# Squaring the MLP activations on other engines, in a one-layer hybrid decoder step on eight cores

## The chip, the cores and the metric

The kernel runs on the 8 cores of one Trainium2 chip. The metric is the device time in microseconds (us) of the slowest core, the median of several executions. Each core has five engines with queues of their own that meet only at semaphores: TensorE (PE), VectorE (DVE), ScalarE (ACT), GpSimd (POOL) and SyncE (SP), which here only starts transfers.

## The reference

One step of a one-layer decoder with model width 1024: 512 tokens of a prompt, and 8 sequences of 8 new tokens with a cache of 2048. A mixer (latent attention beside a state-space part) is followed by an output projection, a residual addition, the MLP, a second residual addition and a final norm. The change is in the part from the first residual on:

```
def rmsnorm(x, g):
    xf = xf * lax.rsqrt(jnp.mean(xf * xf, axis=-1, keepdims=True) + EPS)
    return (xf * g)

def sq_relu_mlp(x, g, w_up, w_down):
    u = jax.nn.relu(jnp.einsum('bld,df->blf', rmsnorm(x, g), w_up))
    return jnp.einsum('blf,fd->bld', u * u, w_down)

xp = xp + sq_relu_mlp(xp, norm_mlp[l], w_up[l], w_down[l])
y_prompt = rmsnorm(xp, norm_final)
```

The hidden width is 4096. All is float32. The norm's factor is one number per token (call it r). Since r is positive, relu(r·v) = r·relu(v), and the square of it is r²·relu(v)².

## The kernel before

Each core owns 64 prompt tokens and one sequence of 8 new ones, 72 tokens (`NO`). All large products are made of three fp32r products: an operand is split into a high part and a low part (the rest), and high×high, high×low and low×high are added in PSUM.

The weights of the output projection (8 units), the up projection (32 units) and the down projection (32 units) come in one stream of DMAs from SP. A unit is a weight tile of 128×1024, half a megabyte; a DMA brings two units (1 MB) into one of 7 slots in SBUF. A slot is loaded again when TensorE has finished both of its old units. For each unit j:

- ScalarE copies the raw weights to a high part `uhi` (`unit_high`, L518), in one of 6 buffers; it waits for the slot and for TensorE to finish unit j − 6.
- VectorE, or GpSimd for every fourth unit (`on_pool`: j % 4 == 3), subtracts `uhi` from the raw weights and writes `low` over them (L1063 and L476).
- TensorE runs 6 matmuls with 512 moving columns (`product`, L1299 to L1301): two column halves, three products each.

In the up projection four units make one block of 512 hidden columns, for 72 tokens, in one PSUM bank; there are 8 blocks (m = 0 to 7) and four banks in turn. A block of the up projection then goes this way:

1. VectorE reads the bank, takes the maximum with 0, multiplies by r and writes `ru` (L1193). It does so in its queue after `low` of the unit at place 4m + 8 of the up and down units, and first waits for the block's last matmul.
2. GpSimd multiplies `ru` by itself and writes `us` (L484), in its queue right after its `low` of place 4m + 7.
3. TensorE transposes `us` into another bank (`hidden_turned`, L1642), after block m + 1 (block 0: after the first unit of block 2; block 7: after the fourth unit of the down projection). These transposes are in TensorE's own queue, so everything behind them waits too.
4. ScalarE copies the bank to `hidH` (L778) and VectorE subtracts to get `hidL` (L1199), both in their queues after unit 4m + 13.

Then the down projection uses `hidH` and `hidL` as the stationary operands, adds 32 units up in two banks, and VectorE adds them to the residual `xt` (L1147), multiplies by the final gain (L1210), and scales by the final norm's factor.

The factor r comes from: squares of the first residual with their sums on ScalarE (L755), the sum of two halves on VectorE (`summed`, L1153), a root with the mean and epsilon on ScalarE (`root`, L760), and a reciprocal on VectorE (`inverse_root`, L1159). The same three functions serve the final norm. The order of the work on each engine is written out by hand; there is no planner.

Of the kernel before, what the change touches and what calls it, by code (L numbers as in the profile page):

```python
# [5 lines left out]
D = 1024  # L17
# [6 lines left out]
NO = OWN + TS  # L24
# [13 lines left out]
EPS = 1e-6  # L38
# [7 lines left out]
S_UP = S_OUT + KT  # L46
# [13 lines left out]
UP_BANK = (0, 1, 4, 5)  # L60
J_UP, J_DOWN, N_UNIT = KT, KT + 32, KT + 64
# [33 lines left out]
def build(nc, win_d, str_d, x_d, xo_d, xt_d, gf_d, kv_d, kr_d, pt_d, sub_d, h0_d, sc_d, wuq_d, wuk_d, wuv_d, vec_d, con_d,  # L95
          y_o, c_o, kr_o, sp_o, ss_o, cn_o):
    f32, f32r, i32 = mybir.dt.float32, mybir.dt.float32r, mybir.dt.int32
    ALU, ACT, AX = mybir.AluOpType, mybir.ActivationFunctionType, mybir.AxisListType
    ctx = ExitStack()
    with ctx:  # L100
# [52 lines left out]
        small = new("small", [P, 32])  # L153
# [80 lines left out]
        ru = [at(f"ru{i}", [NO, 512], pad_o + 2048 * i) for i in range(2)]  # L234
        us = [at(f"us{i}", [NO, 512], pad_o + 4096 + 2048 * i) for i in range(2)]
# [22 lines left out]
        xt, gf, yt = (at(n, [NO, D], c_at + 4096 * i) for i, n in enumerate(("xt", "gf", "yt")))  # L258
# [37 lines left out]
        def half(ap, n):  # L296
            return ap[:, HD * n:HD * n + HD]
# [71 lines left out]
        def _(pool):  # L369
# [21 lines left out]
            for k in range(1, 4):  # L391
                pool.wait_ge(sem("x_squared"), k + 1)
                m = pool.tensor_tensor(sqx[:, 0, :], sqx[:, 0, :], sqx[:, k, :], ALU.add)
# [79 lines left out]
            for j in range(3, N_UNIT, 4):  # L473
                pool.wait_ge(sem("hi_ready"), j + 1)
                s, b, _ = unit(j)
                pool.tensor_tensor(lows[s][:, b, :], slots[s][:, b, :, :].rearrange("p k n -> p (k n)"),  # L476
                                   uhi[j % N_HIGH][:].bitcast(f32), ALU.subtract).then_inc(sem("lo_pool"), 1)
                m = (j - J_UP - 7) // 4
                if 0 <= m < 8:
                    pool.wait_ge(sem("up_relu"), m + 1)  # L480
                    if m >= 2:

                        pool.wait_ge(sem("hid_tr"), m - 1)
                    pool.tensor_tensor(us[m % 2][:], ru[m % 2][:], ru[m % 2][:], ALU.mult).then_inc(sem("up_squared"), 1)  # L484

        @block.scalar
        def _(act):
# [19 lines left out]
            def unit_high(j):  # L507

                s, b, uses = unit(j)
                act.wait_ge(sem(f"slot_arrived{s}"), 16 * uses)  # L510
                if j >= N_HIGH:

                    act.wait_ge(sem("blocks_done"), S_OUT + j - N_HIGH + 1)
                elif j >= 4:
                    act.wait_ge(sem("olat_mm"), 2)
                else:
                    act.wait_ge(sem("h_mm"), 1)
                act.activation(uhi[j % N_HIGH][:], slots[s][:, b, :, :].rearrange("p k n -> p (k n)"), ACT.Copy  # L518
                               ).then_inc(sem("hi_ready"), 1)
# [94 lines left out]
            for n in range(2):  # L614
                m = act.activation(kr3[RP * n:RP * n + RP, :], krR[0:RP, 0:TP], ACT.Copy)
            m.then_inc(sem("att_high"), 1)
            act.wait_ge(sem("qr_ready"), 1)
            for n in (0, 2):
                m = act.activation(q3[RP * n:RP * n + RP, :], qrP[:].rearrange("p h n -> p (h n)"), ACT.Copy)
# [135 lines left out]
                act.activation(half(sq2, h % 2), half(xt, h % 2), ACT.Square, accum_out=small[0:NO, 20 + h % 2:21 + h % 2]  # L755
                               ).then_inc(sem("res_squared"), 1)

            def root(n):
                act.wait_ge(sem("res_summed"), n + 1)
                act.activation(small[0:NO, 22:23], small[0:NO, 22:23], ACT.Sqrt, bias=eps[0:NO], scale=1.0 / D  # L760
                               ).then_inc(sem("res_root"), 1)

            unit_high(10)
            turned_high(0)
# [3 lines left out]
            unit_high(12)  # L768
            squared(1)
            unit_high(13)  # L770
            root(0)
            for j in range(J_UP + 6, N_UNIT):
                unit_high(j)
                m = (j - J_UP - 13) // 4
                if (j - J_UP) % 4 == 1 and 0 <= m < 8:

                    act.wait_ge(sem("hid_tr"), m + 1)
                    act.activation(hidH[:, 4 * m:4 * m + 4, :],  # L778
                                   bank(6 + m % 2)[:, 0:4 * NO].rearrange("p (a n) -> p a n", a=4), ACT.Copy
                                   ).then_inc(sem("hid_high"), 1)  # L780
            squared(2)
            squared(3)
            root(1)
            act.wait_ge(sem("scale_ready"), 2)
            act.wait_ge(sem("y_gained"), 2)
            link(act.activation(half(yt, 1), half(yt, 1), ACT.Copy, scale=small[0:NO, 25:26]))
# [3 lines left out]
        def _(dve):  # L790
# [155 lines left out]
            for h in range(H):  # L946
                rows = slice(RP * (h % 4), RP * (h % 4) + RP)
                dve.tensor_copy(qrP[:, h, :], tq[0][rows, h // 4, 0:OWN])
                m = dve.tensor_copy(qrD[:, h, :], tq[0][rows, h // 4, OWN:NO])
# [4 lines left out]
            for a in range(4):  # L954
                m = dve.tensor_copy(qpb[RP * a:RP * a + RP, a, :], qrD[:].rearrange("p h n -> p (h n)"))
# [74 lines left out]
            for g in range(2):  # L1030
                m = dve.tensor_tensor(gs[:, 4 * g:4 * g + 4, :], gs[:, 4 * g:4 * g + 4, :], each(cbs[:, g, :], 4), ALU.mult)
# [9 lines left out]
            for j in range(4):  # L1041
                own = xc[:, j, PRIOR:T]
                m = dve.scalar_tensor_tensor(own, own, vec[:, V_D + j:V_D + j + 1], ysm[:, j, :], ALU.mult, ALU.add)
# [100 lines left out]

            def residual(h):

                dve.tensor_tensor(half(xt, h % 2), half(xt, h % 2), bank(2 + h % 2)[0:NO, :], ALU.add  # L1147
                                  ).then_inc(sem("res_ready"), 1)

            def summed(n):  # L1150

                dve.wait_ge(sem("res_squared"), 2 * n + 2)
                dve.tensor_tensor(small[0:NO, 22:23], small[0:NO, 20:21], small[0:NO, 21:22], ALU.add  # L1153
                                  ).then_inc(sem("res_summed"), 1)

            def inverse_root(n):

                dve.wait_ge(sem("res_root"), n + 1)
                dve.reciprocal(small[0:NO, 24 + n:25 + n], small[0:NO, 22:23]).then_inc(sem("scale_ready"), 1)  # L1159

            def gained(h):

# [14 lines left out]
            low(10)  # L1177
            gained(1)
            low(12)
            summed(0)  # L1180
            low(13)
            inverse_root(0)
            for j in range(J_UP + 6, N_UNIT):
                low(j)
                m = (j - J_UP - 8) // 4
                if (j - J_UP) % 4 == 0 and 0 <= m < 8:

                    dve.wait_ge(sem("blocks_done"), S_UP + 4 * m + 4)
                    if m == 0:
                        dve.wait_ge(sem("scale_ready"), 1)  # L1190
                    if m >= 2:
                        dve.wait_ge(sem("up_squared"), m - 1)
                    dve.tensor_scalar(ru[m % 2][:], bank(UP_BANK[m % 4])[0:NO, :], 0.0, small[0:NO, 24:25], ALU.max, ALU.mult  # L1193
                                      ).then_inc(sem("up_relu"), 1)
                m = (j - J_UP - 13) // 4
                if (j - J_UP) % 4 == 1 and 0 <= m < 8:

                    dve.wait_ge(sem("hid_high"), m + 1)
                    dve.tensor_tensor(hidL[:, 4 * m:4 * m + 4, :],  # L1199
                                      bank(6 + m % 2)[:, 0:4 * NO].rearrange("p (a n) -> p a n", a=4),  # L1200
                                      hidH[:, 4 * m:4 * m + 4, :].bitcast(f32), ALU.subtract).then_inc(sem("hid_split"), 1)
            for h in range(2):
                if h == 0:
                    dve.wait_ge(sem("half_done"), 2)
                else:
                    dve.wait_ge(sem("blocks_done"), N_STREAM)
                residual(2 + h)

                dve.wait_ge(sem("res_ready"), h + 3)
                dve.tensor_tensor(half(yt, h), half(xt, h), half(gf, h), ALU.mult).then_inc(sem("y_gained"), 1)  # L1210
            summed(1)
            inverse_root(1)
            dve.wait_ge(sem("y_gained"), 1)
            dve.wait_ge(sem("scale_ready"), 2)
            dve.tensor_scalar(half(yt, 0), half(yt, 0), small[0:NO, 25:26], None, ALU.mult).then_inc(sem("y_ready"), 1)
# [2 lines left out]
        def _(pe):  # L1218
# [426 lines left out]
            for m_ in range(8):  # L1645
                if m_ >= 4:

                    pe.wait_ge(sem("up_relu"), m_ - 3)
                for i in range(4):
                    if m_ == 0 and i % 2 == 0:  # L1650
                        pe.wait_ge(sem("x2_split"), i // 2 + 1)
                    for n in range(2):
                        k = 2 * i + n
                        product(J_UP + 4 * m_ + i, n, xg2H[:, k, :], xg2L[:, k, :], bank(UP_BANK[m_ % 4])[0:NO, :],
                                start=k == 0, stop=k == KT - 1, done=n == 1)
                    if m_ == 0 and i == 0:
                        residual_turned(1)
                    if m_ == 2 and i == 0:
                        hidden_turned(0)
                if m_ >= 2:  # L1660
                    hidden_turned(m_ - 1)
# [146 lines left out]
```

## Time and profile before

| | |
|---|---|
| median of 3 runs | 295.06 us (294.61 to 295.73) |
| span of the profiled execution, slowest core | 290.9 us |
| spans of the eight cores | 284.7 to 290.9 us |
| its own time beside the span | not on the page; the median is 4.2 us above the span |
| busy TensorE, VectorE, ScalarE, GpSimd | 256.8, 205.9, 161.1, 128.0 us |
| up and down projection, TensorE | about 176 to 284 us |

The span runs from the first to the last instruction of one core. The busy time of an engine also contains what an instruction spends held up after it has started. A matmul's end is modelled, so matmuls overlap in the list; the distance between their starts tells the pace. Line numbers are those of the kernel before.

### The profile page before, as it was taken

The page shows a single profiled execution, that of the slowest core. Times are in us where ns is not written, and L with a number is a line of the kernel's source. Part 1 is how long each engine was busy: PE and PEld are TensorE (multiplying, and loading weights), DVE is VectorE, ACT ScalarE, POOL GpSimd, SP SyncE. Part 2 cuts the span into 40 slices and gives each one's busy share as a digit, 9 for nine tenths or more (in the row PEclk, how much of TensorE's full clock was granted, in tenths as well). Part 3 has the DMA queues.
Part 4 walks back from the last instruction along what each step waited for, and adds up shares of the span by engine and source line. Part 5 has one row for each costly group of instructions (what it writes and reads, how often), then busy time and mean ns, then how long its engine had stood idle before and what let it go on. Part 6 is the DMA issues. An engine that isn't in the chain of part 4 may idle for free.

```text
span 290.9 us, 4009 instructions; the slowest of 8 cores (284.7 to 290.9 us)
## 1 busy us (share of the span) xinstructions
PE 256.8 (88%) x1532; PEld 197.9 (68%) x1532; DVE 205.9 (71%) x291; ACT 161.1 (55%) x238; POOL 128.0 (44%) x96
## 2 busy tenths in 40 slices
PE   7499997999599999998979998589679939999991
PEld 2499997899499988877958654355346526666660
DVE  0657829999987766637978668938936963887934
ACT  2594194832444138744816849447527726777713
POOL 3046332613310513306750324797765794346440
PEclk9789999999989999758999999979959968999999
DMA  5998974704000499920114739958957975999601
GB/s 121 290 327 246 301 292 151 251 0 158 0 0 2 150 279 310 344 117 0 39 35 144 224 130 341 326 217 311 296 159 261 323 241 164 341 315 314 238 0 41
DMA packets 10533, 56.74 MB, mean 195 GB/s; under 512 B 2122, under 2 KB 2122, under 8 KB 5074
## 3 DMA queue, kind: packets, MB, share of 16 engines
q1 hardware_dynamic: 9142, 52.72, 54.9%
q0 software_dynamic: 224, 2.36, 2.5%
q10 hardware_dynamic: 1148, 1.41, 1.7%
q8 instruction: 12, 0.20, 0.3%
q14 instruction: 7, 0.06, 0.1%
HBM read 55.55 MB, written 0.93 MB: 194 GB/s over the span
## 4 chain that ended last, share of the span: by engine, by line
PE 61%; DVE 14%; POOL 8%; DMA 7%; issue 5%; ACT 4%; SPq 1%; DVEq 0%; ACTq 0%
PE pair L1299 10%; PE pair L1301 9%; PE pair L1300 9%; PE pair L1231 8%; POOL us L484 8%; DMA wraw<-in_win 4%; DMA xw<-in_x 3%; PE pair L1287 2%; DVE cacc L874 2%; PE pair L1320 1%; PE pair L1503 1%; PE pair L1642 1%; PE pair L1443 1%; DVE low L1063 1%; DVE rk L911 1%
## 5 line engine op out<-in xcount | busy, mean ns | idle before, releaser
L1063 DVE TENSOR_TENSOR low<-slot,uhi 128x1024 fp32r<-128x1024 f32 x54 | 80.7, 1518 | 21.4 <-ACT uhi L518 21.2
L518 ACT ACTIVATE uhi<-slot 128x1024 fp32r<-128x1024 f32 x72 | 75.3, 1057 | 26.8 <-PE pair L1301 25.8
L476 POOL TENSOR_TENSOR low<-slot,uhi 128x1024 fp32r<-128x1024 f32 x18 | 47.3, 2626 | 49.1 <-ACT uhi L518 49.1
L1231 PE MATMUL pair<-xh,whi 128*128 128x260 f32 x128 | 37.6, 294 | 0.0
L1231 PE MATMUL pair<-xl,whi 128*128 128x260 f32 x128 | 36.8, 287 | 0.0
L1231 PE MATMUL pair<-xh,wlo 128*128 128x260 f32 x128 | 36.7, 287 | 0.0
L484 POOL TENSOR_TENSOR us<-ru 72x512 f32<-72x512 f32 x8 | 29.8, 3720 | 9.1 <-DVE ru L1193 9.1
L1299 PE MATMUL pair<-uhi,xg2H 128*72 128x512 f32 x64 | 27.2, 426 | 1.2 <-DVE xg2L L1168 1.1
L1301 PE MATMUL pair<-uhi,xg2L 128*72 128x512 f32 x64 | 26.9, 420 | 0.0
L1300 PE MATMUL pair<-low,xg2H 128*72 128x512 f32 x64 | 26.8, 418 | 0.0
L1299 PE MATMUL pair<-uhi,hidH 128*72 128x512 f32 x64 | 26.0, 406 | 0.0
L1301 PE MATMUL pair<-uhi,hidL 128*72 128x512 f32 x64 | 25.9, 404 | 0.0
L1300 PE MATMUL pair<-low,hidH 128*72 128x512 f32 x64 | 25.8, 403 | 0.0
L1231 PEld LDWEIGHTS pair<-xh,whi 128*128 128x128 f32 x128 | 25.0, 195 | 0.1
L1231 PEld LDWEIGHTS pair<-xl,whi 128*128 128x128 f32 x128 | 24.9, 194 | 0.0
L1231 PEld LDWEIGHTS pair<-xh,wlo 128*128 128x128 f32 x128 | 24.7, 193 | 0.0
L379 POOL TENSOR_TENSOR wlo<-wraw,whi 128x1024 fp32r<-128x1024 f32 x6 | 14.3, 2382 | 13.5 <-ACT whi L505 13.5
L1287 PE MATMUL pair<-xg,slot 128*128 128x72 f32 (+1 forms) x144 | 16.4, 275 | 0.0
L1287 PEld LDWEIGHTS pair<-xg,slot 128*128 128x128 f32 x144 | 16.2, 192 | 0.2 <-issue 0.2
L469 POOL TENSOR_TENSOR ckvL<-ckv,ckvH 128x512 fp32r<-128x512 f32 x8 | 11.2, 1409 | 10.9 <-PE pair L1529 10.9
L1642 PE MATMUL pair<-con,us 72*128 72x72 f32 x32 | 4.1, 260 | 13.1 <-POOL us L484 13.1
L1299 PEld LDWEIGHTS pair<-uhi,xg2H 128*72 128x72 f32 x64 | 9.8, 154 | 7.8 <-DVE xg2L L1168 2.2
(317 smaller groups left out, 514.5 us busy)
## 6 DMA issues: line engine op xcount, KB each, us to landing
slot<-in_str SPq DMA_DIRECT2D x40, 1024.0 KB, 7.7
wraw<-in_win SPq DMA_DIRECT2D x8, 512.0 KB, 7.6
xw<-in_x SPq DMA_DIRECT2D x4, 520.0 KB, 10.7
wuq<-in_wuq SPq DMA_DIRECT2D x1, 1152.0 KB, 14.2
con<-in_con SPq DMA_DIRECT2D x1, 524.0 KB
wuk<-in_wuk SPq DMA_DIRECT2D x1, 512.0 KB, 9.4
wuv<-in_wuv SPq DMA_DIRECT2D x1, 512.0 KB, 4.3
slot<-in_str SPq DMA_DIRECT2D x1, 512.0 KB, 8.1
```

Source lines behind the costliest of these rows:

```text
L379: pool.tensor_tensor(wlo[g % 3][:], wraw[g % 3][:], whi[g % 3][:].bitcast(f32), ALU.subtract).then_inc(sem("w_split"), 1)
L469: pool.tensor_tensor(ckvL[:, 2 * q:2 * q + 2, :], ckv[:, 2 * q:2 * q + 2, :], ckvH[q][:].bitcast(f32), ALU.subtract).then_inc(sem("ckv_spl ...
L476: pool.tensor_tensor(lows[s][:, b, :], slots[s][:, b, :, :].rearrange("p k n -> p (k n)"), uhi[j % N_HIGH][:].bitcast(f32), ALU.subtract). ...
L484: pool.tensor_tensor(us[m % 2][:], ru[m % 2][:], ru[m % 2][:], ALU.mult).then_inc(sem("up_squared"), 1)
L518: act.activation(uhi[j % N_HIGH][:], slots[s][:, b, :, :].rearrange("p k n -> p (k n)"), ACT.Copy).then_inc(sem("hi_ready"), 1)
L1063: dve.tensor_tensor(lows[s][:, b, :], slots[s][:, b, :, :].rearrange("p k n -> p (k n)"), uhi[j % N_HIGH][:].bitcast(f32), ALU.subtract).t ...
L1231: m = pe.matmul(pair[u][:, h, 0:HALF], a[g % 3][:, k, :], b[:, k, h * HALF:(h + 1) * HALF], start=k == 0 and q == 0, stop=k == KT - 1 and ...
L1287: m = pe.matmul(out, slots[s][:, b % 2, k, :], rhs(k), start=start and n == 0, stop=stop and n == KT - 1)
L1299: pe.matmul(out, aH, wH, start=start, stop=False)
L1300: pe.matmul(out, aH, wL, start=False, stop=False)
L1301: m = pe.matmul(out, aL, wH, start=False, stop=stop)
L1642: m = pe.transpose(bank(6 + m_ % 2)[:, NO * k:NO * k + NO], us[m_ % 2][:, P * k:P * k + P], ident[0:NO, 0:NO])
```

## The change

GpSimd no longer squares. ScalarE gets `rectified(m)`: it reads the block from PSUM, takes Relu and writes `ru`, without the factor r, in its queue after `unit_high` of place 4m + 8. VectorE then reads the same bank again, takes the maximum with 0, multiplies by `ru` and writes `us`, at the place where it wrote `ru` before. r² = 1 / (mean + epsilon) is made on VectorE alone (three linked instructions, no root) and is applied in the second residual addition. The wait of TensorE before it overwrites a bank is now for the square.

```diff
-                m = (j - J_UP - 7) // 4
-                if 0 <= m < 8:
-                    pool.wait_ge(sem("up_relu"), m + 1)
-                    if m >= 2:
-                        pool.wait_ge(sem("hid_tr"), m - 1)
-                    pool.tensor_tensor(us[m % 2][:], ru[m % 2][:], ru[m % 2][:], ALU.mult).then_inc(sem("up_squared"), 1)
...
+            def rectified(m):
+                act.wait_ge(sem("blocks_done"), S_UP + 4 * m + 4)
+                if m >= 2:
+                    act.wait_ge(sem("up_squared"), m - 1)
+                act.activation(ru[m % 2][:], bank(UP_BANK[m % 4])[0:NO, :], ACT.Relu).then_inc(sem("up_relu"), 1)
...
-            root(0)
             for j in range(J_UP + 6, N_UNIT):
                 unit_high(j)
+                m = (j - J_UP - 8) // 4
+                if (j - J_UP) % 4 == 0 and 0 <= m < 8:
+                    rectified(m)
...
+            def scaled_residual(h):
+                dve.scalar_tensor_tensor(half(xt, h), bank(2 + h)[0:NO, :], small[0:NO, 24:25], half(xt, h), ALU.mult, ALU.add
+                                         ).then_inc(sem("res_ready"), 1)
+            def inverse_mean_square():
+                dve.wait_ge(sem("res_squared"), 2)
+                link(dve.tensor_tensor(small[0:NO, 23:24], small[0:NO, 20:21], small[0:NO, 21:22], ALU.add))
+                link(dve.tensor_scalar(small[0:NO, 23:24], small[0:NO, 23:24], 1.0 / D, EPS, ALU.mult, ALU.add))
+                dve.reciprocal(small[0:NO, 24:25], small[0:NO, 23:24]).then_inc(sem("scale_ready"), 1)
...
-                    dve.wait_ge(sem("blocks_done"), S_UP + 4 * m + 4)
-                    if m == 0:
-                        dve.wait_ge(sem("scale_ready"), 1)
+                    dve.wait_ge(sem("up_relu"), m + 1)
                     if m >= 2:
-                        dve.wait_ge(sem("up_squared"), m - 1)
-                    dve.tensor_scalar(ru[m % 2][:], bank(UP_BANK[m % 4])[0:NO, :], 0.0, small[0:NO, 24:25], ALU.max, ALU.mult
-                                      ).then_inc(sem("up_relu"), 1)
+                        dve.wait_ge(sem("hid_tr"), m - 1)
+                    dve.scalar_tensor_tensor(us[m % 2][:], bank(UP_BANK[m % 4])[0:NO, :], 0.0, ru[m % 2][:],
+                                             ALU.max, ALU.mult).then_inc(sem("up_squared"), 1)
...
-                residual(2 + h)
+                if h == 0:
+                    dve.wait_ge(sem("scale_ready"), 1)
+                scaled_residual(h)
...
-                    pe.wait_ge(sem("up_relu"), m_ - 3)
+                    pe.wait_ge(sem("up_squared"), m_ - 3)
```

## Rows read from the trace of the kernel before

**Rows 1.** The page, busy us (share of the span) xinstructions:

```profile
PE 256.8 (88%) x1532; PEld 197.9 (68%) x1532; DVE 205.9 (71%) x291; ACT 161.1 (55%) x238; POOL 128.0 (44%) x96
```

**Rows 2.** Costliest groups of the page: busy us, mean ns, idle before:

```profile
L484 POOL TENSOR_TENSOR us<-ru 72x512 f32<-72x512 f32 x8 | 29.8, 3720 | 9.1 <-DVE ru L1193 9.1
```

**Rows 3.** Waits, 176 to 281 us: us in total, times, longest:

```profile
ACT uhi L518 <- PE pair L1301: 23.4, 48, 2.2
PE pair L1642 <- POOL us L484: 13.1, 4, 4.5
```

**Rows 4.** Window 214 to 220 us, engines' busy us (instructions), PEclk, DMA, GB/s:

```profile
214.00:220.00 6.00, 6.00 (x19) 3.38 (x18) 1.40 (x2) 2.13 (x3) 2.17 (x3) 0.62 0.52 176
```

**Rows 5.** The chain of waits: start us, us, what:

```profile
192.24 0.43 PE pair L1299
...
197.58 0.23 PE pair L1301
...
283.57 0.70 DVE xt L1147
```

**Rows 6.** GpSimd's timeline: start us, us, instruction, idle before it:

```profile
172.86 2.89 POOL L476 TENSOR_TENSOR low<-slot,uhi 128x1024 fp32r<-128x1024 f32 x1 [7.07 <-ACT uhi L518]
...
201.84 2.39 POOL L476 TENSOR_TENSOR low<-slot,uhi 128x1024 fp32r<-128x1024 f32 x1
206.06 6.38 POOL L484 TENSOR_TENSOR us<-ru 72x512 f32<-72x512 f32 x1 [1.82 <-DVE ru L1193]
...
214.73 1.03 POOL L484 TENSOR_TENSOR us<-ru 72x512 f32<-72x512 f32 x1
```

**Rows 7.** VectorE's timeline:

```profile
173.69 0.46 DVE L1165 TENSOR_TENSOR xg<-pair,vec 128x288 f32<-128x288 f32 x1 [0.19 <-PE pair L1624]
174.66 1.41 DVE L1168 TENSOR_TENSOR xg2L<-xg,xg2H 128x288 fp32r<-128x288 f32 x1 [0.51 <-ACT xg2H L750]
...
201.78 3.54 DVE L1063 TENSOR_TENSOR low<-slot,uhi 128x1024 fp32r<-128x1024 f32 x1 [0.80 <-ACT uhi L518]
...
205.90 1.21 DVE L1063 TENSOR_TENSOR low<-slot,uhi 128x1024 fp32r<-128x1024 f32 x1
207.04 0.45 DVE L1199 TENSOR_TENSOR hidL<-pair,hidH 128x288 fp32r<-128x288 f32 x1
207.40 2.34 DVE L1063 TENSOR_TENSOR low<-slot,uhi 128x1024 fp32r<-128x1024 f32 x2
209.67 0.74 DVE L1193 TENSOR_SCALAR ru<-pair,small 72x512 f32<-72x512 f32 x1
210.33 1.21 DVE L1063 TENSOR_TENSOR low<-slot,uhi 128x1024 fp32r<-128x1024 f32 x1
...
216.98 1.23 DVE L1063 TENSOR_TENSOR low<-slot,uhi 128x1024 fp32r<-128x1024 f32 x1 [2.81 <-ACT uhi L518]
```

**Rows 8.** Groups of instructions, 176 to 281 us:

```profile
L1063 DVE TENSOR_TENSOR low<-slot,uhi 128x1024 fp32r<-128x1024 f32 x45 | 68.8, 1554 | 20.1 <-ACT uhi L518 20.0
...
L476 POOL TENSOR_TENSOR low<-slot,uhi 128x1024 fp32r<-128x1024 f32 x15 | 38.6, 2570 | 28.1 <-ACT uhi L518 28.1
```

**Rows 9.** Groups of instructions by shape, whole span:

```profile
L874 DVE SCALAR_TENSOR_TENSOR cacc<-pad,vec,cacc 128x523 f32<-128x523 f32 x12 | 11.3, 940 | 0.4
...
L1147 DVE TENSOR_TENSOR xt<-xt,pair 72x512 f32<-72x512 f32 x4 | 2.7, 684 | 5.2 <-PE pair L1301 5.2
...
L702 ACT ACTIVATE CTr<-pair 128x512 f32<-128x512 f32 x4 | 2.4, 592 | 1.9 <-PE pair L1529 1.9
```

**Rows 10.** Window 250 to 274 us:

```profile
250.00:274.00 24.00, 24.00 (x106) 14.73 (x105) 19.82 (x14) 18.22 (x19) 12.57 (x5) 1.00 0.95 323
```

**Rows 11.** ScalarE's timeline:

```profile
163.25 1.28 ACT L740 ACT_TABLE_LOAD   x1
...
273.97 1.06 ACT L518 ACTIVATE uhi<-slot 128x1024 fp32r<-128x1024 f32 x1 [0.32 <-DMA slot<-in_str]
```

**Rows 12.** SP's timeline, 166 to 170 us:

```profile
169.34 0.33 SPq L329 DMA_DIRECT2D slot<-in_str  x1
```

More of the change, by code:

```diff
@@ L756, in squared @@
                                ).then_inc(sem("res_squared"), 1)
[L758 to L761, printed above, removed]
+            def rectified(m):
[3 more added lines that the diff above has]
+                act.activation(ru[m % 2][:], bank(UP_BANK[m % 4])[0:NO, :], ACT.Relu).then_inc(sem("up_relu"), 1)
             unit_high(10)
@@ L782, in _ @@
             squared(3)
-            root(1)
+            act.wait_ge(sem("res_summed"), 1)
+            act.activation(small[0:NO, 22:23], small[0:NO, 22:23], ACT.Sqrt, bias=eps[0:NO], scale=1.0 / D
+                           ).then_inc(sem("res_root"), 1)
             act.wait_ge(sem("scale_ready"), 2)
@@ L1145, in residual @@
             def residual(h):
[L1147 to L1159, printed above, removed]
+                dve.tensor_tensor(half(xt, h), half(xt, h), bank(2 + h)[0:NO, :], ALU.add).then_inc(sem("res_ready"), 1)
+            def scaled_residual(h):
[6 more added lines that the diff above has]
+                dve.reciprocal(small[0:NO, 24:25], small[0:NO, 23:24]).then_inc(sem("scale_ready"), 1)
             def gained(h):
@@ L1179, in _ @@
             low(12)
-            summed(0)
+            inverse_mean_square()
             low(13)
-            inverse_root(0)
             for j in range(J_UP + 6, N_UNIT):
@@ L1206, in _ @@
                     dve.wait_ge(sem("blocks_done"), N_STREAM)
-                residual(2 + h)
+                if h == 0:
+                    dve.wait_ge(sem("scale_ready"), 1)
+                scaled_residual(h)
                 dve.wait_ge(sem("res_ready"), h + 3)
                 dve.tensor_tensor(half(yt, h), half(xt, h), half(gf, h), ALU.mult).then_inc(sem("y_gained"), 1)
-            summed(1)
-            inverse_root(1)
+            dve.wait_ge(sem("res_squared"), 4)
+            dve.tensor_tensor(small[0:NO, 22:23], small[0:NO, 20:21], small[0:NO, 21:22], ALU.add
+                              ).then_inc(sem("res_summed"), 1)
+            dve.wait_ge(sem("res_root"), 1)
+            dve.reciprocal(small[0:NO, 25:26], small[0:NO, 22:23]).then_inc(sem("scale_ready"), 1)
             dve.wait_ge(sem("y_gained"), 1)
```

## The prediction

> **What bounds the kernel now.** I read the engine shares first. TensorE is busy 88% of the span, VectorE 71% [rows 1]: by the shares alone this is a TensorE kernel, and moving the squares should do nothing. The costliest groups speak against that: the eight squares on GpSimd take 29.8 us, 3720 ns each [rows 2]. The waits in the MLP (176 to 281 us) show who suffers: TensorE's transposes waited 13.1 us for the squares, four times, up to 4.5 us [rows 3].
>
> The windows show further damage: right after such a stall TensorE is busy all the time, at a granted clock of 0.62 [rows 4], which is mostly the lower of its two levels (1.2 against 2.4 GHz). There the chain of waits gives 0.43 us to a matmul, at the upper level 0.23 [rows 5]. About 8, 13 and 10 matmuls ran low after the three long stalls (31 × 0.2 = 6.2 us, 6.6 with the transposes among them). So on TensorE's side the squares cost 13.1 + 6.6 = 19.7 us.
>
> Why is a square slow? In GpSimd's timeline one square takes 1.03 us and another 6.38 us [rows 6]. VectorE's timeline beside it explains that: from 205.90 to 211.54 us it runs without a gap (`low`, `hidL`, two `low`, `ru`, `low`), and the square that started at 206.06 ends at 212.44, 0.90 us after VectorE stops [rows 6, 7]. The other way round, VectorE's `low` at 201.78 takes 3.54 us instead of 1.21 because a GpSimd `low` runs from 201.84 to 204.23. So a VectorE `low` and a GpSimd instruction exclude each other, and a run of VectorE instructions without a gap isn't broken into, even where it holds `hidL` or `ru`, which read PSUM. When such a PSUM reader comes in while GpSimd is running, it isn't held up: `xg` at 173.69 takes 0.46 us inside a GpSimd `low` (172.86 to 175.75), while `xg2L` at 174.66, all from SBUF, takes 1.41 us for as many elements.
>
> The Trainium skill, "SBUF — State Buffer", section on who interferes with whom, has the rule: VectorE with two SBUF inputs and GpSimd reading SBUF share one read interface under an exclusive lock, and a VectorE instruction with at most one SBUF input outside the 2-port modes doesn't contend. The trace agrees for `low`, `xg2L` and `xg` [rows 6, 7]. By that rule alone a waiting square would be let in during `ru`; the trace shows that it was not.
>
> Count what goes through this pair of engines from 176 to 281 us: 45 VectorE `low`, 15 GpSimd `low` [rows 8], 8 squares. Two `low` in a row take 2.34 us, one 1.21 [rows 7], so one adds 1.13. A square that takes 1.03 us alone adds 0.90, so I take 0.13 off a GpSimd `low` as well: 2.39 − 0.13 = 2.26. From one start to the next `ru` adds 0.66 and `hidL` 0.36 us [rows 7]. Sum: 45 × 1.13 + 15 × 2.26 + 8 × (0.90 + 0.66 + 0.36) = 50.9 + 33.9 + 15.4 = 100.2 us of 105. VectorE and GpSimd together, not TensorE, bound the MLP; 4.8 us are slack.
>
> **The change part by part.** The profiled span is 290.9 us against a median of 295.06; the page gives no other time for that execution, so I leave the 4.2 us around the span as they are.
>
> *Squares leave GpSimd:* 8 × 0.90 = 7.2 us go from the pair's sum.
>
> *VectorE's part:* `ru` (0.74 us) [rows 7] becomes an instruction that multiplies max(PSUM, 0) by `ru` from SBUF. The trace doesn't show it in this form; nearest are a PSUM + SBUF addition of the same size, 0.684 us, and a three-operand instruction of 523 columns from SBUF, 0.94 us in the mean with waits for GpSimd in it [rows 9]. I take 0.74, nearest to the first, so no difference; bounds −0.4 and +1.6 us for eight.
>
> *ScalarE's part:* eight new Relu of 72×512 from PSUM. Nearest: a copy of 512 columns from PSUM, 0.592 us [rows 9]; I take 0.6, together 4.8 us. ScalarE idled 23.4 us in the MLP because TensorE had not freed `uhi` [rows 3], and that covers it. Queued behind the Relu of block m is `uhi` of unit 4m+9 (units of up and down projection counted from 0, four to a block), and the `low` engines wait for that. But that `uhi` waits for the same event as the Relu, the end of unit 4m+3; it comes 0.6 us later, still 5 units before TensorE wants it, and a unit is 6 matmuls of 0.23 us, 1.4 us: 7.0 us ahead. Were the cover gone, it would cost the full 4.8 us.
>
> *VectorE's new wait for the Relu:* behind it stand all later `low` and `hidL`. VectorE comes to the wait after `low` of unit 4m+8, which ends 1.06 + 1.21 = 2.3 us or more after unit 4m+2; the Relu can be done 1.4 + 0.65 = 2.05 us after it. So 0 us; exposed each time it would be 0.65 × 8 = 5.2 us. `ru` shows no idle before it at 209.67 [rows 7], so its input wasn't late. The waits of TensorE for the square before it reuses a bank are for a block four back: 0.
>
> *The chain to the transposes:* Relu and square need 0.6 + 0.74 us and two handovers, some 1.5 us, after a block's last matmul, plus VectorE's queue; TensorE asks for them one block (5.6 us) later. The stall goes in this form. Late next is the pair's total, seen as waits for `low`.
>
> *Norm factor squared and moved:* the early root and its two VectorE partners become three tiny linked VectorE instructions, which I estimate 0.3 us longer on VectorE, once. The last two additions gain a factor, +0.0 to +0.5 us together on the final path by [rows 9]; I take +0.2 in all. SP's and ScalarE's transfers are untouched but for when slots come free.
>
> *Sum:* −7.2 + 0.2 = −7.0. Then the slack of 4.8 us. It arises after TensorE's stalls, when `uhi` isn't freed: VectorE idle 2.81 us ahead of 216.98 [rows 7]. Also a GpSimd `low` can now lie beside some of the eight squares and eight `hidL` (8 × 1.0 us). Bounds for the two: 0 and −12.8. I take −3.5, a good two thirds of the slack and no overlap, since the waiting GpSimd instruction was never let in during a run. Together −10.5 us: **284.5 us**.
>
> **Floors.** TensorE alone: −19.7, 275.4 us. The stream: 250 to 274 us moved at a DMA share of 0.95 and 323 GB/s [rows 10], so a slot (1.049 MB) takes 3.25 us and four units 6.5 us, against TensorE's 5.6. ScalarE already had one wait for a slot, at 273.97 [rows 11]. From the issue at 169.34 [rows 12] there are 27.5 slots, 89.4 us; begun at about 171 us they land by 260.4 at the earliest; with `uhi` 1.06, `low` 1.21 and two units 2.8 TensorE ends at 265.5 where it now ends at 283.6 [rows 5]: −18.1, 277.0 us.
>
> **Rivals.**
> A. *The stream becomes the bound* (0.20). GpSimd's `low` fits beside the PSUM readers, and TensorE runs on until it meets the slots: 277 to 281, say 279 us. For: the DMA share near 1. Against: the pair keeps 93 us of work, and slots are asked for only when TensorE frees them.
> B. *Exposed waits* (0.17). The 7.2 us go, but VectorE waits for Relus: −7.0 + 5.2 = −1.8 at worst, −7 at best: 288 to 293, say 290.5 us.
> C. *The stall changes its place* (0.04). TensorE's wait for squares becomes an equal one for GpSimd's `low`: 295 us.
> D. *Slower* (0.05). GpSimd's `low` is held off behind whole runs of VectorE as the square was; TensorE stalls 4.3 us each time and then runs low for 2.2. Three such stalls cost 19.7 us before; the fourth decides, and four give 295.1 + 6.5 = 301.6 us. For: the runs, 5.6 us long. Against: this `low` can be asked for 7.0 − 1.1 − 2.3 = 3.6 us ahead. Table loads would work the same way: a pair about each Relu is 16 × 1.28 = 20.5 us. But Square, Copy and Sqrt share ScalarE without one after that at 163.25 us [rows 11].
>
> The Trainium skill, "ScalarE: Activation LUTs", says of tables loaded as sets that relu is in every set; no row before shows a Relu.
>
> **How the numbers follow.** Forecast 0.54 (281 to 288), A 0.20, B 0.17, C 0.04, D 0.05. A change under 0.5% (1.5 us) can't be told from none. Only C is one: faster 0.91, same 0.04, slower 0.05. The range leaves out B's far half, C and D: 278.5 to 289.5.
>
> **What would show it.** Right: no squares on GpSimd; the new square 0.7 to 0.8 us, Relu 0.6; TensorE's wait for squares under 2 us; VectorE's mean `low` still well over 1.21 us; TensorE's last matmul near 273 us of the span; at most one stretch at the low clock. Wrong: ScalarE waiting several us for slots (A), VectorE waiting for Relus (B), TensorE waiting four times over 3 us for GpSimd's `low`, or table loads after 164 us (D).

## The result and the profile after

| | before | after |
|---|---|---|
| median | 294.84 us (293.89 to 295.73, 4 runs) | 280.68 us (279.61 to 287.47, 4 runs) |
| ratio | | 0.9545, 95% interval 0.9462 to 0.9629 |
| span of the profiled execution | 290.9 us | 278.7 us (its own time 280.53) |

The change makes the kernel 4.5% faster; 284.5 us were forecast, in a range of 278.5 to 289.5. The ratio uses undisturbed runs alone, and of the four runs after it leaves out two (287.47 and 279.61 us).

First the page of the kernel after, its engine shares and three of its costliest groups (busy us, mean ns, idle before and its releaser).

```profile
PE 253.0 (91%) x1532; PEld 196.6 (71%) x1532; DVE 209.9 (75%) x292; ACT 164.2 (59%) x245; POOL 116.5 (42%) x88
...
L1051 DVE TENSOR_TENSOR low<-slot,uhi 128x1024 fp32r<-128x1024 f32 x54 | 85.1, 1603 | 12.0 <-ACT uhi L500 11.9
L465 POOL TENSOR_TENSOR low<-slot,uhi 128x1024 fp32r<-128x1024 f32 x18 | 65.2, 3627 | 57.9 <-ACT uhi L500 57.9
L500 ACT ACTIVATE uhi<-slot 128x1024 fp32r<-128x1024 f32 x72 | 75.3, 1055 | 19.7 <-PE pair L1291 19.0
```

Against [rows 1, 2] the squares are gone from GpSimd. Its `low` now costs 3627 ns in the mean of the whole span; before it was 2626, or 2570 in the MLP alone [rows 8]. A GpSimd `low` that has VectorE to itself takes 2.4 us, so the rest is held-up time. It is the square's old trouble, moved. The new instructions, grouped by shape:

```profile
L1178 DVE SCALAR_TENSOR_TENSOR us<-pair,ru 72x512 f32<-72x512 f32 x8 | 5.4, 677 | 0.0
L745 ACT ACTIVATE ru<-pair 72x512 f32<-72x512 f32 x8 | 4.7, 592 | 5.8 <-PE pair L1291 5.8
L1139 DVE SCALAR_TENSOR_TENSOR xt<-pair,small,xt 72x512 f32<-72x512 f32 x2 | 1.5, 744 | 5.3 <-PE pair L1291 5.3
```

The new square takes 0.68 us and never waited for the Relu (0.0 idle). The Relu takes 0.59 us, as the copy in [rows 9]. The waits in the MLP, 175 to 272 us, which answer to [rows 3]:

```profile
ACT uhi L500 <- PE pair L1291: 16.6, 36, 4.1
DVE low L1051 <- ACT uhi L500: 10.6, 10, 2.2
...
PE pair L1289 <- POOL low L465: 5.6, 2, 3.1
```

TensorE's 13.1 us for squares are 0. In their place stand two waits for GpSimd's `low`, 5.6 us in all. The timelines of GpSimd and VectorE, which answer to [rows 6, 7], show the second case where `low` is held off and one where it is let in:

```profile
209.69 5.28 POOL L465 TENSOR_TENSOR low<-slot,uhi 128x1024 fp32r<-128x1024 f32 x1 [2.44 <-ACT uhi L500]
215.50 2.82 POOL L465 TENSOR_TENSOR low<-slot,uhi 128x1024 fp32r<-128x1024 f32 x1 [0.53 <-ACT uhi L500]
221.30 12.35 POOL L465 TENSOR_TENSOR low<-slot,uhi 128x1024 fp32r<-128x1024 f32 x2 [2.98 <-ACT uhi L500]
...
210.36 2.34 DVE L1051 TENSOR_TENSOR low<-slot,uhi 128x1024 fp32r<-128x1024 f32 x2
212.63 0.68 DVE L1178 SCALAR_TENSOR_TENSOR us<-pair,ru 72x512 f32<-72x512 f32 x1
213.23 2.83 DVE L1051 TENSOR_TENSOR low<-slot,uhi 128x1024 fp32r<-128x1024 f32 x1
...
222.56 2.35 DVE L1051 TENSOR_TENSOR low<-slot,uhi 128x1024 fp32r<-128x1024 f32 x2
224.83 0.68 DVE L1178 SCALAR_TENSOR_TENSOR us<-pair,ru 72x512 f32<-72x512 f32 x1
225.43 1.21 DVE L1051 TENSOR_TENSOR low<-slot,uhi 128x1024 fp32r<-128x1024 f32 x1
```

From 221.30 on two `low` of GpSimd share 12.35 us, because VectorE doesn't pause until 228.14: the first ends 2.3 us after that, at about 230.4, so it took 9 us. But the `low` at 209.69 ends at 214.97, 2.27 us after VectorE's pair of `low` ends at 212.70: it was let in there, beside the new square, and VectorE's `low` at 213.23 was held up for it.

All eight cores can be compared by the MLP length, from the end of the second `xg2L` to the first final addition on VectorE (in the kernel after on its slowest core 175.3 to 271.4 us). I use it from here on, as it leaves out what differs between cores in the earlier stages. The wait column is TensorE's own, for products of the other engines from 170 us on, without the 1.1 us for that `xg2L` (which only the last kernel doesn't have).

```
kernel                      MLP length of the cores   median   TensorE waits   ratio to before
before                      107.0 to 109.2            108.2    13.1 to 13.4    1
factor_only                 106.5 to 107.3            107.0    12.7 to 13.1    0.9929
yield_square                103.7 to 103.8            103.8    11.4 to 12.9    0.9863
square_act                   98.5                      98.5     6.8 to 7.3     0.9627
before_all_dve               95.9 to 98.2              96.4     6.7 to 7.9     0.9597
after                        91.8 to 96.1              94.3     3.3 to 5.7     0.9545
dummy_write2                 91.9 to 96.1              94.5     4.7 to 5.7     0.9643
dummy_read2                  93.7 to 93.8              93.7     3.9 to 4.0     0.9552
yield_low                    91.9 to 92.0              92.0     2.2 to 2.3     0.9410
all_dve                      86.9                      86.9     0.0            0.9364
both_act_all_dve             86.9 to 87.1              86.9     0.0            0.9304
act_squares_all_dve_early    86.8 to 87.8              87.1     0.0 to 0.4     0.9282
```

### The profile page after: what moved, and what is told of

Same layout as the page of the kernel before. It is cut to its first block, busy times and chain, and to the rows that moved or that the text cites. A ratio compares the mean times of both kernels' runs of the same rounds, so it can differ in the third digit from the quotient of the medians.

```text
span 278.7 us, 4009 instructions; the slowest of 8 cores (270.2 to 278.7 us)
## 1 busy us (share of the span) xinstructions
PE 253.0 (91%) x1532; PEld 196.6 (71%) x1532; DVE 209.9 (75%) x292; ACT 164.2 (59%) x245; POOL 116.5 (42%) x88
## 4 chain that ended last, share of the span: by engine, by line
PE 62%; DVE 13%; DMA 7%; POOL 6%; ACT 6%; issue 4%; SPq 1%; ACTq 0%; DVEq 0%
PE pair L1289 10%; PE pair L1291 9%; PE pair L1290 9%; PE pair L1221 8%; POOL low L465 6%; DMA wraw<-in_win 4%; PE pair L1277 3%; DMA xw<-in_x 2%; ACT uhi L500 2%; PE pair L1310 2%; DVE cacc L862 2%; PE pair L1493 1%; PE pair L1433 1%; DVE rk L899 1%; PE pair L1452 1%
## 5 line engine op out<-in xcount | busy, mean ns | idle before, releaser
L1051 DVE TENSOR_TENSOR low<-slot,uhi 128x1024 fp32r<-128x1024 f32 x54 | 85.1, 1603 | 12.0 <-ACT uhi L500 11.9
L465 POOL TENSOR_TENSOR low<-slot,uhi 128x1024 fp32r<-128x1024 f32 x18 | 65.2, 3627 | 57.9 <-ACT uhi L500 57.9
L1289 PE MATMUL pair<-uhi,xg2H 128*72 128x512 f32 x64 | 26.1, 408 | 3.7 <-POOL low L465 2.5
L1291 PE MATMUL pair<-uhi,xg2L 128*72 128x512 f32 x64 | 25.7, 402 | 0.0
L1290 PE MATMUL pair<-low,xg2H 128*72 128x512 f32 x64 | 25.6, 400 | 0.0
L1221 PEld LDWEIGHTS pair<-xh,whi 128*128 128x128 f32 x128 | 24.4, 190 | 0.4 <-DVE wlo L795 0.3
L1221 PEld LDWEIGHTS pair<-xl,whi 128*128 128x128 f32 x128 | 24.3, 190 | 0.0
L1289 PEld LDWEIGHTS pair<-uhi,xg2H 128*72 128x72 f32 x64 | 9.2, 144 | 10.1 <-POOL low L465 3.0
L1289 PEld LDWEIGHTS pair<-uhi,hidH 128*72 128x72 f32 x64 | 9.2, 144 | 9.3 <-POOL low L465 3.6
L487 ACT ACTIVATE whi<-wraw 128x1024 fp32r<-128x1024 f32 x7 | 7.4, 1052 | 10.7 <-DMA wraw<-in_win 9.2
```

What stands on the lines that cost most here:

```text
L487: act.activation(dst, src, ACT.Copy).then_inc(sem("w_high"), 1)
L1051: dve.tensor_tensor(lows[s][:, b, :], slots[s][:, b, :, :].rearrange("p k n -> p (k n)"), uhi[j % N_HIGH][:].bitcast(f32), ALU.subtract).t ...
L1221: m = pe.matmul(pair[u][:, h, 0:HALF], a[g % 3][:, k, :], b[:, k, h * HALF:(h + 1) * HALF], start=k == 0 and q == 0, stop=k == KT - 1 and ...
L1289: pe.matmul(out, aH, wH, start=start, stop=False)
L1290: pe.matmul(out, aH, wL, start=False, stop=False)
L1291: m = pe.matmul(out, aL, wH, start=False, stop=stop)
```

## The experiments

The theory to test: VectorE's `low` and GpSimd's SBUF instructions exclude each other, and their sum bounds the MLP (the sum theory). The rival: not the sum counts, but that a single instruction on TensorE's path is held off behind a run of VectorE (the hold-off theory).

**factor_only.** The part with the norm factor alone, squares as before.

```diff
-dve.tensor_scalar(ru[m % 2][:], bank(UP_BANK[m % 4])[0:NO, :], 0.0, small[0:NO, 24:25], ALU.max, ALU.mult)
+dve.tensor_scalar(ru[m % 2][:], bank(UP_BANK[m % 4])[0:NO, :], 0.0, 1.0, ALU.max, ALU.mult)
...
-residual(2 + h)
+scaled_residual(h)
```

> The kernel before with only the second part of the change: the squared norm factor applied in the last addition; ru on VectorE (without the factor) and the squares on GpSimd stay. Pair theory (VectorE and GpSimd exclude each other and their sum bounds the MLP): the eight squares of 0.90 us remain in the sum, so 295 us, within 1 us of the kernel before, and TensorE's wait for squares stays near 13 us. Rival (the early root and the wait for the factor held the MLP up): 3 us or more faster.

Measured: 291.83 us, ratio 0.9929 (0.9884 to 0.9974), so about 2.1 us faster. TensorE's wait for squares stayed (13 us). The MLP is 1.2 us shorter in the median. One piece is seen: with a constant in place of the per-token factor `ru` takes 0.676 instead of 0.737 us, 0.5 us over eight blocks. The early root is also gone from ScalarE. The pair theory's "within 1 us" missed: the part brings something. The interval reaches from 0.8 to 3.4 us, so the rival's 3 us are just inside it, and this run doesn't tell which wait or instruction the gain comes from.

**square_act.** The squares alone, moved to ScalarE; `ru` stays on VectorE with its factor.

```diff
-pool.tensor_tensor(us[m % 2][:], ru[m % 2][:], ru[m % 2][:], ALU.mult).then_inc(sem("up_squared"), 1)
...
+act.wait_ge(sem("up_relu"), m + 1)
...
+act.activation(us[m % 2][:], ru[m % 2][:], ACT.Square).then_inc(sem("up_squared"), 1)
```

> The kernel before with only the squares moved: ScalarE squares ru (Square, 72x512, about 0.62 us) behind its uhi of place 4m+9; VectorE still makes ru from PSUM with the norm factor. Pair theory: all that counts is that GpSimd no longer squares, so about 281 us (279 to 284), as the changed kernel, with TensorE's wait for squares gone. Rival (the form with Relu on ScalarE and a second read of PSUM brings part of the gain): 285 us or more.

Measured: 282.61 us, ratio 0.9627 (0.9546 to 0.9708). Most of the gain (3.7 of 4.5%) comes from the squares leaving GpSimd, wherever they go. The expected end of TensorE's wait for squares did not come: all cores have 98.5 us, and TensorE waits 0.8 us a block for ScalarE's square, seven times, because it comes after `uhi` of place 4m+9 and after `ru`.

**dummy_read2.** The changed kernel, with 0.90 us a block of SBUF-reading GpSimd work for nobody. It writes into `yt`, which is free until the end, and VectorE waits for the last of it before it uses `yt`. (First forms of this run and of the next, dummy_read and dummy_write, had a tile of their own, for which SBUF had no room; they gave no time.)

```diff
+pool.wait_ge(sem("up_relu"), (j - J_UP - 7) // 4 + 1)
...
+pool.tensor_tensor(half(yt, 0), half(gf, 0), half(gf, 0), ALU.mult).then_inc(sem("idle_done"), 1)
```

> The changed kernel, and GpSimd also multiplies a 72x512 tile of SBUF by itself at the place of the old square (after its low of place 4m+7 and after the Relu of block m), into a tile that nobody reads. Pair theory: 8 x 0.90 us come back into the sum of VectorE and GpSimd: ratio to the kernel before 0.975 to 0.985 (287 to 290 us), with TensorE waiting for GpSimd's low. Rival (what counted was the chain ru, square, transposes, for which nobody waits here): 0.955, as the changed kernel.

Measured: 279.74 us, ratio 0.9552 (0.9482 to 0.9623), as the changed kernel; the pair theory expected 0.975 to 0.985. By its total this speaks for the hold-off theory. The timeline says more (first GpSimd, then VectorE):

```profile
190.84 2.50 POOL L465 TENSOR_TENSOR low<-slot,uhi 128x1024 fp32r<-128x1024 f32 x1 [1.99 <-ACT uhi L505]
193.74 1.59 POOL L471 TENSOR_TENSOR yt<-gf 72x512 f32<-72x512 f32 x1 [0.40 <-issue]
197.32 2.48 POOL L465 TENSOR_TENSOR low<-slot,uhi 128x1024 fp32r<-128x1024 f32 x1 [2.00 <-ACT uhi L505]
...
191.00 0.68 DVE L1183 SCALAR_TENSOR_TENSOR us<-pair,ru 72x512 f32<-72x512 f32 x1
191.60 2.83 DVE L1056 TENSOR_TENSOR low<-slot,uhi 128x1024 fp32r<-128x1024 f32 x1
194.35 0.44 DVE L1189 TENSOR_TENSOR hidL<-pair,hidH 128x288 fp32r<-128x288 f32 x1
194.72 2.83 DVE L1056 TENSOR_TENSOR low<-slot,uhi 128x1024 fp32r<-128x1024 f32 x2
```

The pair is full: VectorE has no gap, and a block takes 197.32 − 190.84 = 6.48 us. The instructions that exclude each other make 3 × 1.13 + 2.26 + 0.90 = 6.55 us. So the two PSUM readers, `us` and `hidL`, now cost nothing: they lie beside GpSimd's instructions. The sum theory holds here with this correction. That the dummy work makes nothing dearer I explain so: the changed kernel has 5.65 us of exclusive work a block but stands still twice while GpSimd's `low` is held off, and the steady order here has no such stall (TensorE waits eight times, 1.3 us at most).

**dummy_write2.** The same place, two memsets of the tile, which read no SBUF.

```diff
+for _ in range(2):
+    pool.memset(half(yt, 0), 0.0).then_inc(sem("idle_done"), 1)
```

> The same place, but GpSimd only writes: two memsets of the 72x512 tile one after the other, reading nothing from SBUF. If only GpSimd instructions that read SBUF exclude a VectorE low: ratio 0.955 to 0.96, as the changed kernel, and memsets of even duration beside running VectorE instructions. Rival (any GpSimd instruction excludes VectorE): 0.975 or more, memsets of several us.

Measured: 281.91 us, ratio 0.9643 (0.9568 to 0.9718), MLP lengths as in the changed kernel. The interval reaches the 0.96 of the first expectation and ends below the rival's 0.975. The trace decides:

```profile
209.73 5.11 POOL L465 TENSOR_TENSOR low<-slot,uhi 128x1024 fp32r<-128x1024 f32 x1 [1.56 <-ACT uhi L507]
214.79 1.10 POOL L472 MEMSET yt<- 72x512 f32 x2
...
213.10 2.83 DVE L1058 TENSOR_TENSOR low<-slot,uhi 128x1024 fp32r<-128x1024 f32 x1
```

VectorE's `low` was held until GpSimd's `low` ended at 214.84 and ended 1.09 us later, at 215.93; both memsets (to 215.89) lie beside it, at their usual 0.55 us each. A write-only GpSimd instruction isn't part of the exclusion. The Trainium skill, "SBUF — State Buffer", section on who interferes with whom, names only GpSimd instructions that read SBUF as the ones that contend with a VectorE instruction with two SBUF inputs, and the trace agrees.

**yield_square.** The kernel before; VectorE waits for the square behind `ru`.

```diff
 dve.tensor_scalar(ru[m % 2][:], ...).then_inc(sem("up_relu"), 1)
+dve.wait_ge(sem("up_squared"), m + 1)
```

> The kernel before, and VectorE waits behind ru for GpSimd's square of the same block before it goes on with its low, so that the square meets an idle VectorE. MLP length is from the end of the second xg2L to the first final addition: 107.0 to 109.2 us before, 91.8 to 96.1 with the change. Hold-off theory (the cost was the square held off behind a run of VectorE while TensorE waited for it; the sum of work is not the bound): squares take 1.03 us each, TensorE's wait for them falls from 13 to under 3 us, MLP length 94 to 100 us, ratio 0.95 to 0.975. Sum theory (VectorE and GpSimd together are full, 100 of 105 us): the new wait adds 8 times 0.3 us or more of idle time, no gain, ratio 1.00 to 1.03.

Measured: 289.93 us, ratio 0.9863 (0.9794 to 0.9932), between the two. On every core the MLP is 103.8 us. GpSimd's timeline:

```profile
193.16 1.04 POOL L484 TENSOR_TENSOR us<-ru 72x512 f32<-72x512 f32 x1 [4.09 <-DVE ru L1193]
194.16 2.38 POOL L476 TENSOR_TENSOR low<-slot,uhi 128x1024 fp32r<-128x1024 f32 x1
201.01 1.04 POOL L484 TENSOR_TENSOR us<-ru 72x512 f32<-72x512 f32 x1 [4.46 <-DVE ru L1193]
...
208.85 1.04 POOL L484 TENSOR_TENSOR us<-ru 72x512 f32<-72x512 f32 x1 [4.46 <-DVE ru L1193]
```

No square is held off any more, all take 1.04 us, and a block still takes 7.84 us. With `ru` before the square and `hidL` between two `low`, the sum is 3 × 1.13 + 2.26 + 0.90 + 0.66 + 0.36 = 7.57 us, plus about 0.25 us of handover. TensorE (5.8 us a block) still waits, 12.9 us in all, now for VectorE's `low`. So hold-off cost about 4 us of the MLP (108.2 − 103.8) or, with the handovers that the new wait adds (8 × 0.25), about 6. The hold-off theory alone (94 to 100 us) falls here. A limit of this run: its wait itself makes VectorE stand still for the square, so 7.84 us is the pace of this order, and the kernel before need not have the same.

**before_all_dve.** The kernel before; VectorE makes every `low` from place 8 on, GpSimd only squares.

```diff
 def on_pool(j):
-    return j % 4 == 3
+    return j % 4 == 3 and j < J_UP + 8
```

> The kernel before, ru and GpSimd's squares as they were, but every low from place 8 of the up units on made by VectorE (1.13 instead of 2.26 us of the pair's time; GpSimd has only the squares left). Sum theory: the sum falls from 100 to about 84 us, clearly faster, ratio 0.95 or less. Hold-off theory: VectorE has 4 x 1.13 + 0.66 + 0.37 = 5.5 us in a block of 5.8 and gives GpSimd hardly a gap, so squares take 4 to 7 us in up to all eight blocks and TensorE still waits for them, 10 to 25 us in all: ratio 0.97 to 1.03.

Measured: 281.21 us, ratio 0.9597 (0.9525 to 0.967): the intervals overlap with the change's, with all squares still on GpSimd. It lies between the two expectations (0.95 or less, 0.97 or more) and nearer to that of the sum theory. Squares were held off less often than I expected (median 1.9 us, two of 4.5, one pair 8.14 us); TensorE's one long wait of 5.0 us comes from that pair.

```profile
184.17 8.14 POOL L485 TENSOR_TENSOR us<-ru 72x512 f32<-72x512 f32 x2 [1.82 <-DVE ru L1194]
199.39 1.90 POOL L485 TENSOR_TENSOR us<-ru 72x512 f32<-72x512 f32 x1 [7.08 <-DVE ru L1194]
```

**yield_low.** The changed kernel; VectorE waits for GpSimd's `low` behind the new square.

```diff
 dve.scalar_tensor_tensor(us[m % 2][:], ...).then_inc(sem("up_squared"), 1)
+dve.wait_ge(sem("lo_pool"), m + 4)
```

> The changed kernel, and VectorE waits behind each new square for GpSimd's low of place 4m+7, so that this low isn't held off behind a run. Hold-off theory: no low of GpSimd over 5 us, TensorE's two waits of 2.5 and 3.1 us for it go, with the low clock; VectorE and GpSimd then have 3 x 1.13 + 2.26 + 0.37 = 6.0 to 6.6 us a block against TensorE's 5.8: MLP length 91 to 94 us on all cores alike, ratio 0.945 to 0.955. Rival (the wait only makes VectorE late): 0.965 or more.

Measured: 276.88 us, ratio 0.941 (0.9329 to 0.949), MLP 92.0 us on all cores and no low clock in the MLP. An added wait makes the MLP shorter (92.0 against 94.3 us in the median, 96.1 on the slowest core; the ratios' intervals overlap a little): it takes away the order in which GpSimd's `low` is held off longest. The expectation that no `low` would be over 5 us is not shown: two in a row still share 8.7 us. But TensorE waits only 2.2 us.

**all_dve.** The changed kernel; GpSimd makes no `low` from place 8 on (the edit of before_all_dve).

> The changed kernel with every low from the third up block on (place 8 of the up units) on VectorE, so that GpSimd does nothing there. Pair theory: VectorE then has 4 x 1.13 + 0.60 + 0.37 = 5.5 us a block against TensorE's 5.8, nothing is held off any more, and the two remaining stalls of 2.5 and 3.1 us with their low clock go; the stream is next. Ratio 0.935 to 0.948 (275 to 279 us), TensorE's waits for low near 0, ScalarE waiting for slots. Rival (one engine can't do the work of two: VectorE falls behind): 0.96 or more, TensorE waiting for VectorE's low all through.

Measured: 273.07 us, ratio 0.9364 (0.9322 to 0.9405), MLP 86.9 us on all cores. The longest waits of ScalarE and VectorE (165 to 270 us) and the window from 194 to 254 us:

```profile
ACT uhi L500 <- DMA slot<-in_str: 13.5, 15, 1.7
...
DVE low L1051 <- ACT uhi L500: 6.9, 9, 1.4
```

```profile
194.00:254.00 60.00, 60.00 (x276) 37.16 (x275) 53.19 (x54) 44.45 (x51) 0.00 (x0) 1.00 0.99 341
```

One engine does in 1.13 us what GpSimd does in 2.26, and nothing is held off. TensorE is busy throughout at the upper clock. ScalarE waited 13.5 us for slots, but TensorE never ran dry: `uhi` is made six units ahead.

**both_act_all_dve.** As all_dve, and ScalarE also squares.

```diff
 act.activation(ru[m % 2][:], bank(UP_BANK[m % 4])[0:NO, :], ACT.Relu).then_inc(sem("up_relu"), 1)
+act.wait_ge(sem("up_relu"), m + 1)
...
+act.activation(us[m % 2][:], ru[m % 2][:], ACT.Square).then_inc(sem("up_squared"), 1)
...
-dve.scalar_tensor_tensor(us[m % 2][:], ...)
```

> As all_dve, and Relu and Square both on ScalarE (0.57 + 0.62 us a block), so that VectorE has 4 x 1.13 + 0.37 = 4.9 us a block and ScalarE 4 x 0.97 + 0.57 + 0.62 + 0.39 = 5.5. If VectorE's 5.5 us a block in all_dve still cost time: 1 to 3 us faster than all_dve. If the stream is the bound by then: the same as all_dve within 1 us. Rival (ScalarE becomes late with uhi): slower than all_dve by 2 us or more.

Measured: 272.32 us, ratio 0.9304 (0.9258 to 0.935). MLP as in all_dve, 86.9 us. The ratios' intervals overlap and the MLP shows no difference: with TensorE as the bound it doesn't matter where the squares are.

**act_squares_all_dve_early.** As both_act_all_dve, and also `low` of places 3 and 7 on VectorE.

```diff
-    return j % 4 == 3 and j < J_UP + 8
+    return j % 4 == 3 and j < J_UP
...
             gained(1)
+            low(11)
             low(12)
```

> As both_act_all_dve, and the low of places 3 and 7 of the up units also on VectorE. The second xg2L, held up 0.94 us by GpSimd's low of place 3, then takes 0.46 us and TensorE's 1.1 us wait for it falls to 0.2; MLP length counted from there stays 86.9. About 1 us faster than both_act_all_dve (ratio 0.926 to 0.933). Rival: VectorE, with one low more at that point, brings another wait of the same size, no difference.

Measured: 272.11 us, ratio 0.9282 (0.9218 to 0.9346), the lowest ratio of all. The second `xg2L` took 0.46 us as expected. Whether it is faster than both_act_all_dve can't be told: the intervals overlap, and four cores have up to 0.9 us more MLP. With all of these three kernels the step of GpSimd's `low` to VectorE brings about 2% on top of the change.

## Why the prediction was right or wrong

**The bound: right for one stage of the MLP.** That VectorE and GpSimd together count there, and not the squares' chain by itself, is borne out by yield_square (7.84 us a block where the sum says 7.57) and by before_all_dve (most of the change's gain with the squares left where they were). But the prediction took one sum over 176 to 281 us, and the MLP has two stages. GpSimd's `low` of units 7, 43 and 63 (of the up and down projection, the last is 63) mark them; first the kernel before:

```profile
179.58 2.51 POOL L476 TENSOR_TENSOR low<-slot,uhi 128x1024 fp32r<-128x1024 f32 x1 [3.82 <-ACT uhi L518]
...
250.24 2.59 POOL L476 TENSOR_TENSOR low<-slot,uhi 128x1024 fp32r<-128x1024 f32 x1 [3.41 <-ACT uhi L518]
...
277.88 3.07 POOL L476 TENSOR_TENSOR low<-slot,uhi 128x1024 fp32r<-128x1024 f32 x1 [2.54 <-ACT uhi L518]
```

Then the kernel after, with unit 19 between:

```profile
178.35 3.08 POOL L465 TENSOR_TENSOR low<-slot,uhi 128x1024 fp32r<-128x1024 f32 x1 [3.36 <-ACT uhi L500]
...
198.07 2.60 POOL L465 TENSOR_TENSOR low<-slot,uhi 128x1024 fp32r<-128x1024 f32 x1 [3.99 <-ACT uhi L500]
...
237.84 2.42 POOL L465 TENSOR_TENSOR low<-slot,uhi 128x1024 fp32r<-128x1024 f32 x1 [4.19 <-ACT uhi L500]
...
265.62 2.76 POOL L465 TENSOR_TENSOR low<-slot,uhi 128x1024 fp32r<-128x1024 f32 x1 [2.86 <-ACT uhi L500]
```

From unit 43 to 63, behind the last square, the kernels take 27.6 and 27.8 us, 5.5 us a block. That is TensorE's own pace, 24 matmuls of 0.23 us, so the change could win nothing there. All of its gain lies between units 7 and 43: 70.7 us before, 59.5 after. And in the kernel after four blocks in a row, unit 19 at 198.07 to unit 35 at 221.30, take 5.8 us each, the pace of all_dve. The pair's exclusive work of 5.65 us a block lies just under that, so after the change the pair's sum is no longer the bound. What is left above TensorE's pace is mainly two stretches in which a `low` of GpSimd is held off.

**The squares' −7.2 us: right in its kind.** Everything predicted of the new instructions came: square 0.68 (0.74 taken), Relu 0.59 (0.6 taken), no idle before the square, TensorE's wait for squares 0, the last table load ahead of the MLP at 162.50 us.

**The slack and the overlap: mis-sized.** This is the term that failed, and with it the reason given for taking no overlap. I took −3.5 us and no overlap with the PSUM readers, since no GpSimd instruction had been let in during a run. The MLP became 13.9 us shorter in the median of the cores (108.2 to 94.3), so, if the squares' 7.2 us are right (square_act moves them alone, and its MLP is 9.7 us shorter with the slack in it), the term is −6.7 us or, less the 1.2 us of factor_only, −5.5. On the two profiled slowest cores alone it is 107.5 − 96.1 = 11.4 us against the 10.7 of the forecast, which looks better than the median says. The forecast's own 281 to 288 us missed 280.7 by a little; that time lies in the 277 to 281 us of rival A, whose bound, the stream, did not occur. The overlap exists: dummy_read2 has both PSUM readers free of charge, and in the kernel after a GpSimd `low` is let in at 212.70 beside the new square. Why there and not at 209.74 in [rows 7]? One difference is the `uhi` for VectorE's next `low`, in ScalarE's timelines of before and after:

```profile
208.08 1.06 ACT L518 ACTIVATE uhi<-slot 128x1024 fp32r<-128x1024 f32 x1 [0.34 <-PE pair L1301]
```

```profile
211.26 0.59 ACT L745 ACTIVATE ru<-pair 72x512 f32<-72x512 f32 x1 [0.26 <-PE pair L1291]
211.75 1.05 ACT L500 ACTIVATE uhi<-slot 128x1024 fp32r<-128x1024 f32 x1
```

Before, it was ready at 209.14, ahead of the end of the `low` in progress. After, the Relu goes first and it is ready at 212.80, 0.1 us too late, so that for a moment no `low` was waiting on VectorE's side. These two places suggest that GpSimd is let in only when VectorE has no `low` ready. The same kernel speaks against that 3.4 us later:

```profile
212.99 1.05 ACT L500 ACTIVATE uhi<-slot 128x1024 fp32r<-128x1024 f32 x1
...
215.98 0.45 DVE L1184 TENSOR_TENSOR hidL<-pair,hidH 128x288 fp32r<-128x288 f32 x1
216.35 4.19 DVE L1051 TENSOR_TENSOR low<-slot,uhi 128x1024 fp32r<-128x1024 f32 x2
```

The GpSimd `low` that starts at 215.50 ends at 218.32, 2.26 us after VectorE's at 213.23 ends (216.06): it was let in beside `hidL`, though the `uhi` of VectorE's next `low` (unit 30, the copy at 212.99) had been ready since 214.04. In dummy_read2 it is so in each steady block. So the overlap is shown, and what decides when GpSimd is let in stays open.

**The norm factor, +0.2 us: wrong in sign.** factor_only shows about −2.1 us (−0.8 to −3.4), of which 1.2 in the MLP, 0.5 of them seen in `ru`; where the rest is stays open.

**The end-to-end sum.** Forecast 284.5, measured 280.7, 3.8 us lower: 0.7 us in the MLP of the profiled cores, 0.8 us because the MLP starts at 175.3 instead of 176.1 us on the slowest core, and 2.4 us around the span (I kept 4.2 us from the median of before; this profiled run has 1.8). The rest is rounding and the +0.2 us.

**The low clock: wrong.** At most one low stretch was forecast; the slowest core has two (windows 188 to 194 and 230 to 236 us, both 0.72), behind the two stalls of TensorE.

**Rival A, the stream: its floor of 277 us was wrong.** In the kernel after ScalarE waited for no slot. The floor rested on 323 GB/s in [rows 10]. With TensorE asking faster the stream gave 341 GB/s over 60 us in all_dve, and that kernel and the two beyond it go below the floor (0.9364 × 294.8 = 276.1 us). The 275.4 us for TensorE alone was nearer, but the last one goes below that too (0.9282 × 294.8 = 273.7). A's first half did happen: GpSimd's `low` does fit beside PSUM readers.

**Rival D happened in part.** I gave GpSimd's `low` 3.6 us of head start and thought that enough. Twice a `low` took 8 to 9 us, some 6 to 7 of them held off, for 5.6 us of TensorE's time and the low clock after. A rival's mechanism can be true without winning; all_dve shows what it cost, 94.3 − 86.9 = 7.4 us, with everything else in it that leaving GpSimd out changes.

**B and C** did not occur: the new square had no idle time before it, and TensorE's wait for GpSimd fell from 13.1 to 5.6 us.

## What to carry to other kernels

When VectorE and GpSimd both read SBUF operands, add up their exclusive instructions against the stage's length, stage by stage, before believing any one engine's share, and price a moved instruction by what it adds to that sum. An instruction that TensorE waits for shouldn't be on GpSimd while VectorE runs without gaps; and where VectorE does the same work in half the time, giving it all the work can be faster than sharing it (0.9364 against 0.9545). After such a change, look first at what else is still queued on the weaker engine: here it inherited the stall.

## What the runs showed of the hardware

- A GpSimd SBUF instruction may lie beside VectorE's PSUM readers, but it starts there only under some orders: not in the run of [rows 7], from 205.90 to 211.54 us, but in each steady block of dummy_read2, where the two readers (0.60 + 0.36 us a block) vanish from the sum. Which order lets it in is open.
- An added wait can shorten the work: yield_low, MLP 92.0 against 94.3 us, and no low clock in the MLP on any core. On the slowest core of yield_square the granted clock stays 1.00 in the MLP too, though TensorE waits 12.9 us there: eight waits of 2.1 us at most, against 4.5 us in [rows 3].
- A maximum and a product with a constant took 0.676 us where a per-token factor took 0.737 us, for 72×512 from PSUM.
- Two memsets of 72×512 on GpSimd took 1.10 us beside a VectorE `low` that wasn't slowed by them.
- The weight stream gave 318 GB/s in the kernel after (200 to 224 us) and 341 GB/s when asked faster, at DMA shares of 0.97 and 0.99: a share near 1 was no proof of a limit.
